# A depthwise convolution of 31 taps as banded matrices over tokens in eight phases, inside a four-layer backbone

### Which function is being tuned?

```python
def _modulate(x, shift, scale):
    return _rmsnorm(x) * (1 + scale) + shift

def _dwconv_centred(x, w, b):                      # 31 taps, one filter per channel
    k = w.shape[0]
    lo = (k - 1) // 2
    hi = k - 1 - lo
    y = lax.conv_general_dilated(x, w[:, None, :], window_strides=(1,), padding=[(lo, hi)],
                                 dimension_numbers=('NWC', 'WIO', 'NWC'), feature_group_count=x.shape[-1])
    return y + b

def _conformer_conv(h, w_pw1, b_pw1, dw_w, dw_b, ln_g, ln_b, w_pw2, b_pw2):
    val, gate = jnp.split(h @ w_pw1 + b_pw1, 2, axis=-1)
    z = val * jax.nn.sigmoid(gate)
    z = _dwconv_centred(z, dw_w, dw_b)
    z = jax.nn.silu(_layernorm(z, ln_g, ln_b))
    return z @ w_pw2 + b_pw2

def _trunk(...):
    ...
        x = x + g1 * y
        h = _modulate(x, sh2, sc2)
        x = x + g2 * _sq_relu_mlp(h, P['w_ff1'][i], P['w_ff2'][i])
```

### What was edited?

Each core's convolution is done with bands in place of diagonals. The gating reads its tokens in order from PSUM and writes z in bf16 sorted by phase (token modulo 8), with a halo of two groups of eight tokens on each side of a sequence. SyncE copies 16 channels x 8 phases onto the 128 partitions (zph). A product with five banded matrices of 128 x 128 (eight phases in, eight phases out, for 16 channels) then covers all 31 taps for 2,048 tokens in 5 matmuls of 256 columns; two such groups make one step Q, 32 steps in all. VectorE spreads each band from 80 numbers per partition that come by DMA. ScalarE takes the result out of PSUM with the bias and squares it; small matmuls add up z and its squares over the channels, per phase; SyncE copies z back to partitions of channels. The gated product, the taps, the evictions and the sums run in one loop, the taps six tiles behind. The layer norm's mean and 1/deviation are worked out once for all tokens on 8 partitions and spread by small matmuls; normalised tiles in phase order feed the output product, block by block, whose residual is put back in token order. The bias of the output product is added to the residual in the loop. The norm ahead of the MLP runs inside the output product, and its last 16 tiles inside the MLP's first. The barriers and the diagonals are gone; weight slots of later stages are renumbered, and the ends of the norms between layers 0 and 1 and inside layer 1 are interleaved.

Runs of removed lines are cut (they are in the listing above).

```diff
+NPH = 8
+NW = 36
+NSH = 5
+CLAG = 6
...
-        zp = scr[:, 0:9152].bitcast(BF16).rearrange("p (c s w) -> p c s w", c=8, s=8)
-        hflat = h[:].rearrange("p c n -> p (c n)")
...
+        zn = [scr[:, 13312 + 1152 * i:14464 + 1152 * i].bitcast(BF16).rearrange("p (a s w) -> p a s w", a=NPH, s=NSEG)
+              for i in range(2)]
+        sg = [scr[:, 15616 + 512 * i:16128 + 512 * i] for i in range(2)]
+        zph = [scr[:, 10240 + 288 * i:10528 + 288 * i].bitcast(BF16).rearrange("p (g s w) -> p g s w", g=2, s=NSEG)
+               for i in range(5)]
+        zev = [scr[:, 11680 + 512 * i:12192 + 512 * i].rearrange("p (g n) -> p g n", g=2) for i in range(2)]
+        zsq = [scr_bf16(12704 + 256 * i, 512).rearrange("p (g n) -> p g n", g=2) for i in range(2)]
+        zcs = [scr_bf16(16640 + 256 * i, 512).rearrange("p (g n) -> p g n", g=2) for i in range(2)]
+        band = [scr_bf16(17152 + 640 * i, 1280).rearrange("p (a n) -> p a n", a=2 * NSH) for i in range(2)]
+        phw = scr_bf16(18432, 8)
+        taps = [scr_f32(18496 + 80 * i, 80).rearrange("p (a n) -> p a n", a=2 * NSH) for i in range(3)]
+        gb = scr_f32(18740, 8)
+        crs = scr[0:8, 10240:10496]
+        cmr = scr[0:8, 10496:10752]
+        ctt = [scr_f32(17152 + 512 * i, 512) for i in range(3)]
+        sq3 = [scr_bf16(15616 + 256 * i, 512) for i in range(SQR)]
         def zc(c):
-            if c < 4:
-                return hflat[:, c * 4096:(c + 1) * 4096].bitcast(F32)
...
+            if c < 5:
+                return scr[:, c * 2048:(c + 1) * 2048]
+            if c < 7:
+                return wr[c - 3][:, :].bitcast(F32)
+            return scr[:, 13312:15360]
+        def zc_tb(c, tb):
+            return zc(c).rearrange("p (a n) -> p a n", a=NPH)[:, :, tb * 64:(tb + 1) * 64]
+        def sq_of(r, q):
+            return (sq3 if r == 3 else sq)[(r * 32 + q) % SQR]
+        def stat_bank(v):
+            return {14: 5, 15: 6}.get(v, 6 + v % 2)
+        def applied(r, q):
+            if r != 3:
+                return [q - BEHIND] if BEHIND <= q < 32 + BEHIND else []
+            if q >= 32:
+                return [q - 16] if q < 48 else []
+            return [2 * q - 48, 2 * q - 47] if q >= 24 else []
...
+            def pw1(i):
+                c, tb = i // 4, i % 4
+                g, cc = c // 2, c % 2
+                w1 = wtile(('pw1', 0, g))[:, 0:4096].rearrange("p (k n) -> p k n", k=8)
+                w.wait_ge(*tile_ready(TILE_AT['pw1', 0, g]))
+                w.wait_ge(s_h, (8 + tb + 1) * 8)
+                if i >= 2:
+                    w.wait_ge(s_zp, i - 1)
+                    w.wait_ge(s_sg, i - 1)
+                for half in range(2):
+                    at = 256 * half + cc * 128
+                    for k in range(NCH):
+                        mm = pe.matmul(ps[:, 2 * (i % 2) + half, :], w1[:, k, at:at + 128],
+                                       h[:, k, tb * TB:(tb + 1) * TB], start=(k == 0), stop=(k == NCH - 1))
+                    mm.then_inc(s_pw1, 1)
+            def taps_product(Q):
+                w.wait_ge(s_fwd[Q % 5], 32 * (Q // 5 + 1))
+                w.wait_ge(s_band, Q + 1)
+                if Q >= 2:
+                    w.wait_ge(s_zev, 2 * (Q - 1))
+                for gi in range(2):
+                    for d in range(NSH):
+                        mm = pe.matmul(ps[:, 4 + Q % 2, gi * 256:(gi + 1) * 256], band[Q % 2][:, gi * NSH + d, :],
+                                       zph[Q % 5][:, gi, :, d:d + 32], start=(d == 0), stop=(d == NSH - 1))
+                mm.then_inc(s_dw, 1)
+            def z_stat(Q):
+                if Q == 0:
+                    w.wait_ge(s_rstd, 12)
+                for bank, src, s in ((6, zcs, s_zcast), (7, zsq, s_zsq)):
+                    w.wait_ge(s, Q + 1)
+                    for gi in range(2):
+                        mm = pe.matmul(ps[0:8, bank, 0:256], phw, src[Q % 2][:, gi, :], start=(Q == 0 and gi == 0),
+                                       stop=(Q == 31 and gi == 1))
+                mm.then_inc(s_zst, 1)
+            def spread(n):
+                tb, half = n // 2, n % 2
+                w.wait_ge(s_fin, 4 if half else 3)
+                w.wait_ge(s_fln, 2)
+                if n >= 3:
+                    w.wait_ge(s_ct, 16 * ((n - 3) // 2) + 15 + (n - 3) % 2)
+                src = cmr if half else crs
+                for a in range(NPH):
+                    mm = pe.matmul(ps[:, n % 3, a * 64:(a + 1) * 64],
+                                   S('phase', a)[0:8, :].to_broadcast([8, 128]), src[:, tb * 64:(tb + 1) * 64],
+                                   start=True, stop=True)
+                mm.then_inc(s_bcm, 1)
             def conf(l):
-                for c in range(NCH):
-                    g, cc = c // 2, c % 2
...
+                w.wait_ge(s_relu, n_f1(l - 1, NG - 1, NTB - 1, G - 1))
+                w.wait_ge(s_fres, n_f2(l - 1, NG - 1, NTB - 1, NCH - 1))
+                for i in range(32 + CLAG + 1):
+                    if 0 <= i - CLAG < 32:
+                        taps_product(i - CLAG)
+                    if 0 <= i - CLAG - 1 < 32:
+                        z_stat(i - CLAG - 1)
+                    if i < 32:
+                        pw1(i)
+                    if i == 0:
+                        for q in range(32 - LAG, 32):
+                            stat(2 * l, q)
+                for n in range(3):
+                    spread(n)
+                for tb in range(NTB):
+                    if tb < 3:
+                        spread(3 + 2 * tb)
+                    for oc in range(NCH):
+                        q = tb * NCH + oc
+                        w2 = wtile(('pw2', 0, oc // 4))[:, 0:4096].rearrange("p (k n) -> p k n", k=8)
+                        w.wait_ge(*tile_ready(TILE_AT['pw2', 0, oc // 4]))
+                        w.wait_ge(s_zs, (tb + 1) * 8)
+                        if q >= 2:
+                            w.wait_ge(s_cres, q - 1)
                         for k in range(NCH):
-                            mm = pe.matmul(ps[:, bv, :], w1[:, k, cc * 128:(cc + 1) * 128],
+                            mm = pe.matmul(ps[:, 3 + q % 2, :], w2[:, k, (oc % 4) * 128:(oc % 4 + 1) * 128],
                                            h[:, k, tb * TB:(tb + 1) * TB], start=(k == 0), stop=(k == NCH - 1))
-                        mm.then_inc(s_pw1, 1)
-                        for k in range(NCH):
...
+                        mm.then_inc(s_pw2, 1)
+                        if q >= LAG:
+                            stat(2 * l + 1, q - LAG)
+                        if oc == 0 and tb < 2:
+                            spread(4 + 2 * tb)
...
+            def gate_half(i):
+                c = i // 4
+                ob1 = SM_OFF['cf_b1'][0]
+                w.wait_ge(s_pw1, 2 * i + 2)
+                if i >= 2:
+                    w.wait_ge(s_zp, i - 1)
+                act.activation(out=sg[i % 2], in_=ps[:, 2 * (i % 2) + 1, :], func=AF.Sigmoid,
+                               bias=sm[:, ob1 + 8 + c:ob1 + 9 + c]).then_inc(s_sg, 1)
+            def z_evict(Q):
+                w.wait_ge(s_dw, Q + 1)
+                if Q >= 2:
+                    w.wait_ge(s_ret[Q % 2], 32 * (Q // 2))
+                    w.wait_ge(s_zcast, Q - 1)
+                    w.wait_ge(s_zst, Q - 1)
+                for gi in range(2):
+                    act.activation(out=zev[Q % 2][:, gi, :], in_=ps[:, 4 + Q % 2, gi * 256:(gi + 1) * 256],
+                                   func=AF.Identity, bias=S('cf_dbp', 2 * Q + gi)).then_inc(s_zev, 1)
+                w.wait_ge(s_zev, 2 * Q + 2)
+                act.activation(out=zsq[Q % 2], in_=zev[Q % 2], func=AF.Square).then_inc(s_zsq, 1)
+            def swish(n):
+                tb, c = n // 8, n % 8
+                olg, olb = SM_OFF['cf_lg'][0], SM_OFF['cf_lb'][0]
+                w.wait_ge(s_ct, 2 * n + 2)
+                act.activation(out=h[:, c, tb * TB:(tb + 1) * TB], in_=ctt[n % 3], func=AF.Silu,
+                               bias=sm[:, olb + c:olb + c + 1], scale=sm[:, olg + c:olg + c + 1]).then_inc(s_zs, 1)
             def conf(l):
-                ob1, odb = SM_OFF['cf_b1'][0], SM_OFF['cf_db'][0]
-                olg, olb = SM_OFF['cf_lg'][0], SM_OFF['cf_lb'][0]
+                for q in range(32, 40):
+                    norm(2 * l, q)
                 table('sigmoid_and_others')
+                gate_half(0)
+                for q in range(40, 32 + BEHIND):
+                    norm(2 * l, q)
+                for i in range(1, 32 + CLAG):
+                    if i >= CLAG:
+                        z_evict(i - CLAG)
+                    if i < 32:
+                        gate_half(i)
+                table('natural_log_exp_and_others')
+                w.wait_ge(s_fin, 3)
+                act.activation(out=crs, in_=crs, func=AF.Ln, bias=S('eps', 0)[0:8, :]).then_inc(s_fln, 1)
+                w.wait_ge(s_fln, 1)
```

(191 more changed lines are left out.)

305 lines of the change are left out of this document (69 added, 236 removed).

### Where does the old version spend its time?

One profiled execution on the slowest core, in us unless ns is written; L12 is line 12 of the kernel. 1 busy time (PEld: TensorE's weight loads), 2 busy tenths in 40 slices (PEclk: granted clock), 3 DMA queues, 4 the chain that ended last, 5 costly groups with the idle time before them and its releaser, 6 DMA issues.

```text
span 3892.8 us, 47946 instructions; the slowest of 8 cores (3885.2 to 3892.8 us)
## 1 busy us (share of the span) xinstructions
PE 3313.4 (85%) x16832; PEld 1464.9 (38%) x16832; DVE 1944.3 (50%) x2821; ACT 1665.5 (43%) x2141; POOL 191.3 (5%) x248
## 2 busy tenths in 40 slices
PE   2576799998999637999999999899999566799998
PEld 0232344443434212444443333344444222334443
DVE  1587644445241156434456666544445587644445
ACT  3688531115210344111267777531115688531115
POOL 1010000000000000000001010000000000000000
PEclk8888899999999868999999999899999788899999
DMA  9241444542000201455344444144544111421222
GB/s 185 32 65 26 109 74 62 82 65 33 12 1 12 32 0 23 65 81 74 44 70 78 87 83 84 28 68 63 87 66 112 19 22 22 110 44 29 37 44 87
DMA packets 216906, 225.45 MB, mean 58 GB/s; under 512 B 36192, under 2 KB 172512, under 8 KB 216672
## 3 DMA queue, kind: packets, MB, share of 16 engines
q0 software_dynamic: 171840, 163.07, 29.6%
q1 hardware_dynamic: 44832, 59.31, 5.0%
HBM read 351.72 MB, written 33.69 MB: 99 GB/s over the span
## 4 chain that ended last, share of the span: by engine, by line
PE 74%; ACT 11%; issue 7%; DVE 6%; DMA 2%; SPq 0%; ACTq 0%; DVEq 0%; POOL 0%; POOLq 0%
PE ps L777 22%; PE ps L759 20%; PE ps L574 6%; PE ps L493 3%; PE ps L680 3%; PE ps L702 3%; PE ps L540 3%; PE ps L470 2%; PE ps L498 2%; PE ps L608 1%; PE ps L558 1%; PE ps L562 1%; ACT scr L1062 1%; PE ps L739 1%; DVE scr L1167 1%
## 5 line engine op out<-in xcount | busy, mean ns | idle before, releaser
L759 PE MATMUL ps<-h,wr 128*128 128x512 bf16 x4096 | 899.7, 379 | 34.7 <-ACT scr L1080 34.3
L777 PE MATMUL ps<-scr,wr 128*128 128x512 bf16 x4096 | 907.8, 379 | 0.0
L1080 ACT ACTIVATE scr<-ps 128x512 f32<-128x512 f32 x512 | 304.2, 595 | 1204.4 <-PE ps L759 1195.9
L1431 DVE TENSOR_TENSOR scr<-scr 128x512 bf16<-128x512 f32 x512 | 354.2, 693 | 564.0 <-ACT scr L1080 564.0
L1441 DVE SCALAR_TENSOR_TENSOR xT<-ps,mod,xT 128x512 f32<-128x512 f32 x512 | 384.2, 750 | 458.0 <-PE ps L777 458.0
L759 PEld LDWEIGHTS ps<-h,wr 128*128 128x128 bf16 x4096 | 397.3, 98 | 524.1 <-issue 55.3
L777 PEld LDWEIGHTS ps<-scr,wr 128*128 128x128 bf16 x4096 | 399.3, 98 | 479.1
L839 ACT ACTIVATE scr<-xT 128x512 bf16<-128x512 f32 x288 | 177.2, 623 | 286.1 <-DVE xT L1441 88.1
L493 PE MATMUL ps<-scr,wr 128*128 128x512 bf16 x256 | 121.9, 476 | 184.5 <-ACT xT L908 78.2
L1062 ACT ACTIVATE scr<-ps 128x1024 bf16<-128x1024 f32 (+3 forms) x256 | 218.3, 853 | 119.3 <-DVE ps L1399 66.9
L1399 DVE TENSOR_TENSOR ps<-ps,scr 128x128 f32<-128x128 f32 (+1 forms) x448 | 197.6, 494 | 131.3 <-PE ps L680 130.3
(11 more groups left out here) (127 smaller groups left out, 2981.5 us busy)
## 6 DMA issues: line engine op xcount, KB each, us to landing
wr<-w_ff POOLq DMA_DIRECT2D x64, 1024.0 KB, 10.6
wr<-w_mod POOLq DMA_DIRECT2D x40, 1024.0 KB, 12.0
xT<-xin SPq DMA_DIRECT2D x56, 256.0 KB, 10.3
scr<-w_mod POOLq DMA_DIRECT2D x8, 1024.0 KB, 16.0
scr<-fbias POOLq DMA_DIRECT2D x16, 512.0 KB, 6.9
k_out<-wr SPq DMA_DIRECT2D x32, 256.0 KB, 2.4
v_out<-wr SPq DMA_DIRECT2D x32, 256.0 KB, 2.8
xd<-xT SPq DMA_DIRECT2D x32, 256.0 KB, 4.0
```

The costliest lines, as they stand in the source:

```text
L759: mm = pe.matmul(ps[:, (v - 1) % 3, :], w1[:, k, (c % 4) * 128:(c % 4 + 1) * 128], h[:, k, tb * TB:(tb + 1) * TB], start=(k == 0), stop=(k ...
L777: mm = pe.matmul(ps[:, 3 + (v - 1) % 3, :], w2[:, k % 4, oc * 128:(oc + 1) * 128], hid[:, k, tb * TB:(tb + 1) * TB], start=(k == 0), stop= ...
L1080: act.activation(out=rl[(v - 1) % 2], in_=ps[:, (v - 1) % 3, :], func=AF.Relu).then_inc(s_relu, 1)
L1431: dve.tensor_tensor(out=hid[:, c, tb * TB:(tb + 1) * TB], in0=r, in1=r, op=ALU.mult).then_inc(s_hid, 1)
```

### How long did it take before?

| | us |
|---|---|
| median of 3 runs (3894.45 to 3905.61) | 3895.01 |
| span of the profiled execution, core 4 | 3892.8 |
| TensorE busy in it | 3313.4 (85%) |
| VectorE busy | 1944.3 (50%) |
| ScalarE busy | 1665.5 (43%) |

### What happened to the run time?

New time over old: 0.9377, so faster.

The kernel became faster: 0.9377 of the time before (95% interval 0.9335 to 0.9418), 3656.3 to 3663.3 us against 3894.5 to 3921.1 us (the middle one 3895), so about 240 us and not the 310 that I forecast.

The account below looks back on a forecast made before the run. TensorE was taken to bound the loop; the convolution layer's terms summed to 287 us in place of 613, a gain of 326, less 15 for strided access, low clock and late transfers: 3,585 us, between 3,545 and 3,650.

Parts of the forecast that it names:

- The base of the subtraction: Convolution layer between the first MLP's last product and the second's first: 613.3 us, from 953.69 to 1566.99.
- the new stage of 287 us: Changed convolution layer, from opening wait through output product, summed to 287 us in place of 613.
- The 68 us that I called norm before the MLP: End of the old convolution layer: 68 us of norm before the MLP starts; in the new kernel inside the MLP.
- The opening and the loop: Start of the new layer: opening wait 10 us, then a loop of 163 us bounded by TensorE.
- the 32 steps at 5.1 us: New loop: per step 3.45 us of gated product and 1.5 of taps and sums, 5.1 with bubbles.
- VectorE's sum of 3.8 us is less than TensorE's 5.1, so TensorE bounds the loop: Loop step: gating halves, band, cast, halo and bias estimated at 3.8 us on VectorE, so TensorE still bounds it.
- Trailing steps, last sums and the first eight tiles: After the loop: six trailing steps 14 us, last sums, Ln/Exp and three spreads 9, first eight normalised tiles 12.
- The copies stay hidden: In the loop: forward copies, returns and taps have some ten us of slack; rival of 16 us serial copies, 3,920 us.
- The output product: After the first eight tiles: 24 steps of 2.4 us, 57; eight of residual and norm products, 18; tables and weights, 4.
- 326: Whole layer: gain of 326 us, from 287 us in place of 613, before the deduction.
- The 15 us that I took off: Deduction from the gain for VectorE's strided writes and reads, a low clock in the output product and late transfers: 15 us.

### Why the prediction had the direction right and the size wrong

I forecast 3,585 us (3,545 to 3,650), 311 us less; the kernel took 3656.3 to 3663.3 us, 0.9377 of before (0.9335 to 0.9418), about 240 us less and just outside the range.

The main cause of the gain was named rightly: the tap products. Five banded matmuls of 256 columns per group of 16 channels replace 31 diagonal ones per tile, 81,920 columns in place of 507,904. With only 5 of 31 taps left in the old kernel, which is the same number of columns, and nothing else changed, the layer took 469.8 us instead of 640.5. That is 170.7 of the 243.0 us that the layer gave, 70%. Next comes the norm ahead of the MLP run inside the output product: put back behind it, the layer grows by 22.9 us and the kernel from 3656.3–3663.3 us to 3683.3–3683.9 us. That leaves 49.4 us, if the two shares, measured in different kernels, may be added. By the two traces they lie in the four serial chains of the layer norm, the barriers and the wait of 13.8 us before the gated product, less what the new loop adds; that share was not taken apart by a run.

**The base of the subtraction was too long: the largest step that failed.** I set the new stage of 287 us against 613.3 us, the time between two rows of the chain of waits that ended last. The second row, the MLP's product at 1566.99 us, is not the first product of the MLP. The timeline shows the MLP at work from 1530.81 us, with its last norm tiles running beside it, and the MLP before it ending at 961.24 and not at 953.69. The 68 us that I called norm before the MLP were 35.2 us, and the rest was the MLP itself. The old layer took 569.6 us by the same borders as my 287. That is 43.7 us of gain that never was there. The chain lists the pieces that released one another; where the engine changes lines in it is not where a stage begins.

**The opening and the loop were sized at 173 us and took 185.1.** Two errors of opposite sign stand behind the 12 us: the opening wait of 10 us was 1.5, and the 32 steps at 5.1 us, 163 in all, took 183.6. TensorE's own time for a step was nearly right (5.27 us once the sorting was done by the reads and the next band was made ahead of the cast). What failed was the step "VectorE's sum of 3.8 us is less than TensorE's 5.1, so TensorE bounds the loop". The sum was 4.55 us (78.72 of 100 us busy, in the first window below, at 5.78 us a step) and still the smaller one. But the band stands behind the gating and the cast in VectorE's queue, and the taps wait for the band: 13 waits, 11.8 us in all, in the 26 steps of core 4; in the six opening steps the gated product itself waited 8.7 us for the gating. The term that was too small is the gating. I had scaled it from an instruction of 0.754 us for 512 elements on ordered addresses, and its two halves took 2.47 us. Writing bf16 numbers 576 bytes apart, token by token, is what costs. With the sorting left out a pair takes 0.88 us, with the sorting done by the reads 1.25, and done by the writes 2.47 (single halves 0.480, 0.669 and 1.418 us). Without the sorting the steps fell to 5.30 us and the layer to 378.8 us, 18.8 less. The Trainium skill says in "SBUF — State Buffer", section "Door 1: The DMA port swizzle (why `[64,N]` ≈ `[32,N]`)", that each access which crosses to another short line of the memory pays a penalty. The trace agrees in direction: the sorting adds 0.19 us to a half when the reads do it, and 0.80 us (pairs) to 0.94 us (durations) when the writes do it. That the crossing of lines is the reason no run here shows.

**Trailing steps, last sums and the first eight tiles were sized at 35 us and took 56.0.** I had the six steps without a gated product at VectorE's 2.4 us, 14 us in all, as if bands could be made ahead. They took 5.6 us each, about 34 us, and this is nearly the whole miss. They stand behind a round trip: tap product, eviction, cast, next band, since the cast came first in VectorE's queue. Making the band before the cast took the six steps with what follows them up to the spreads from 35.4 to 28.5 us, and 5.1 us out of the loop. So the order in the queue explains 6.9 us of the trailing part; with the band made first the tap products there still waited 0.9 to 1.7 us for a band and once 2.92 us for a copy, and the rest was not taken apart. One part of it is TensorE's clock. With gaps of 2.4 us between short products the windows show what was granted:

```profile
1010.00:1110.00 100.00, 91.99 (x524) 46.68 (x523) 78.72 (x84) 38.06 (x71) 0.88 (x1) 1.00 0.43 77
1160.00:1190.00 30.00, 16.10 (x74) 8.21 (x74) 9.98 (x14) 8.31 (x16) 0.00 (x0) 0.66 0.59 104
1190.00:1213.00 23.00, 13.67 (x64) 13.49 (x64) 12.61 (x21) 9.03 (x12) 0.00 (x0) 0.50 0.04 11
1213.00:1291.00 78.00, 72.13 (x351) 35.34 (x351) 58.57 (x91) 47.67 (x71) 2.62 (x3) 0.97 0.28 41
```

(window, us, then busy time and instructions of TensorE, its weight loads, VectorE, ScalarE and GpSimd, granted clock, DMA share, GB/s.) In the loop (first window) the clock is 2.4 GHz, in the trailing steps and the spreads (second and third) mostly 1.2 GHz; a tap product's ten matmuls take 2.29 us there instead of 1.28, and the first three spreads 10.47 us. The Trainium skill's "TensorE: Matmul & The Clock Gate", section "Loop structure matters more than you think", says that the loop nest decides whether matmuls stay at the full clock; the trace agrees, 1.00 against 0.50 to 0.66.

**"The copies stay hidden" missed twice.** In 30 of 32 steps of core 4 it was so. In the kernel after, the taps waited 2.92 and 3.15 us for a copy onto the phases, at 1121.38 and 1169.00 us. Each time a load of 1 MB of output weights had been issued shortly before, at 1107.68 and 1157.22 us. With the sorting by the reads and the band ahead of the cast, core 6 had such waits of 3.15 and 4.90 us, at 1095.42 and 1140.88, 13 and 11 us behind such loads, and they were the largest ones left. Other cores differ: core 6 of the kernel after shows no wait of the taps for a copy. That the loads cause them fits the places but was not tried alone.

**The output product had the right total by luck in part:** 79 us with its tables and weights, 80.1 measured. I had 24 steps at 2.4 us, bound by VectorE's two passes and residual. VectorE repeats them in 2.05 us, and of the first 24 steps of core 4, 17 took 1.94 or 1.95 us, which is TensorE's time for eight products and one for the norm; TensorE was busy 72.13 of 78 us and VectorE 58.57 (last window above). Longer steps of 4.0 to 7.1 us around the start of each block of eight tiles brought the total up to what I had. It also depends on the core: 77.2 to 77.8 us on cores 4 to 7, 82.4 to 84.0 on cores 0 to 3, where the clock stayed low for longer (0.50 from 1200 to 1212 us on core 3; the second to fourth product took 8.16 us on core 0 and 5.35 on core 4). The MLP's first products behind it became 4.1 us longer (74.9 against 70.8), which the sum had left out.

Together: 326, less 43.7 for the base, 36 for the stage (323.2 against 287, measured as one; the three parts above add up to 34) and 4.1 for the MLP, is 242, and the layer gave 243.0. The 15 us that I took off for strided access, a low clock and late copies named things that came, though the clock fell mostly in the trailing steps and the spreads (it was 0.97 in the output product of core 4); they were too small, and nothing covered the base.

### What carries over to other kernels?

Take the length of a stage from the first and the last instruction of its neighbours in the timeline of the engine that bounds it, not from rows of the chain of waits; and where stages overlap, measure both kernels between the same two events. Count the matmul columns first: here they gave 70% of the gain with nothing else changed. An engine whose busy time is below the bound can still hold a loop by the order of its queue. When data must be sorted in passing, try letting the reads do it and write in rows (here 13.5 us of the layer), and in an engine's queue put what another engine waits for ahead of what only follows from its last result (here 13.4 us).

### What did the runs show of the hardware?

A VectorE instruction of 256 elements on 128 partitions with a source in PSUM took 0.480 us in order, 0.669 us with f32 reads in steps of eight, and 1.418 us with bf16 writes 576 bytes apart; two of them in a row took 0.88, 1.25 and 2.47 us. The write pattern counted for more than the number of elements: a band of 1,280 elements written in rows took 1.49 us.

A spread is 8 f32 matmuls of 64 columns and 8 rows in the program, and the trace has two instructions for each: the 24 of the first three spreads are 48 in the trace and took 10.47 us at the clock of 1.2 GHz, 0.22 us each; later ones, at the full clock, took 1.96 us for 16 (0.12 us each). At the low clock they are dear: eight times the columns in bf16 at the full clock take as long (1.73 us for eight of 512).
